# Two-deep instead of four-deep one-hot buffers in the dense-gate stage of a PEER encoder layer

### What does this kernel compute?

```python
v1, i1 = lax.top_k(s1, 16); v2, i2 = lax.top_k(s2, 16)      # 128 sub-keys each, per head
cand = (v1[..., :, None] + v2[..., None, :]).reshape(n, 8, 256)
top_s, top_c = lax.top_k(cand, 16)
e1 = take_along_axis(i1, top_c // 16); e2 = take_along_axis(i2, top_c % 16)
g = softmax(top_s)                                          # gate of expert e1 * 128 + e2
act = gelu(einsum('nhkd,nd->nhk', e_down[idx], x))
y = einsum('nhk,nhkd->nd', g * act, e_up[idx])
```

### What does the change do?

`hot2` is cut from four buffers to two, so that its index is that of `hot1`. One wait ahead of a stamp then covers all three buffers: from the third octet on, VectorE waits for the matmuls of the octet two before it (`bank_ready` 2n - 2) before it writes `hot2`. Before, `hot2` waited for the matmuls of the octet four before (2n - 6) and `mark1` for the gates of the octet two before (`gated`); ScalarE's gates had a wait of their own for the matmuls of the octet two before. Those two waits go.

```diff
-        hot2 = st.hi[:].rearrange("p s k c -> p (s k c)").rearrange("p (i n e) -> p i n e", i=4, n=OCT)
+        hot2 = st.hi[:, 0].rearrange("p k c -> p (k c)").rearrange("p (i n e) -> p i n e", i=2, n=OCT)
...
                         for k in range(4):
-                            o, slot = x // 2, 4 * (x % 2) + k
-                            last = pe.matmul(lin[:, n % 4, :].rearrange("p (e t) -> p t e", t=4)[:, k, :], hot2[:, o % 4, slot, :].bitcast(F32),
-                                             hot1[:, o % 2, slot, :], start=True, stop=True, skip_group_check=True)
+                            o, slot = x // 2 % 2, 4 * (x % 2) + k
+                            last = pe.matmul(lin[:, n % 4, :].rearrange("p (e t) -> p t e", t=4)[:, k, :], hot2[:, o, slot, :].bitcast(F32),
+                                             hot1[:, o, slot, :], start=True, stop=True, skip_group_check=True)
...
                 def gate(i, r):
                     n = i * OCTS + r
                     act.wait_ge(stamped, n + 1)
-                    if n >= 2:
-                        act.wait_ge(bank_ready, 2 * n - 2)
...
-                    if n >= 4:
-                        dve.wait_ge(bank_ready, 2 * n - 6)
+                    if n >= 2:
+                        dve.wait_ge(bank_ready, 2 * n - 2)
                     if n == 0:
                         dve.wait_ge(keys_done, 1)
-                    dve.tensor_tensor(hot2[:, r % 4], keys[:].unsqueeze(1).broadcast_to((P, OCT, NK)),
+                    dve.tensor_tensor(hot2[:, r % 2], keys[:].unsqueeze(1).broadcast_to((P, OCT, NK)),
                                       pairs[:, i, 1, OCT * r:OCT * (r + 1)].unsqueeze(2).broadcast_to((P, OCT, NK)), ALU.is_equal)
-                    if n >= 2:
-                        dve.wait_ge(gated, n - 1)
```

### What does the profiler show before the change?

The page is one execution under the profiler, slowest core; times in us unless marked ns, Lnnn a source line. Parts: engine busy times, 40 slices in busy tenths (PEclk is TensorE's granted clock), DMA queues, the critical chain, the costliest instruction groups (busy, mean ns, idle before and its releaser), DMA issues. The chain is left out here.

```text
span 2877.6 us, 37911 instructions
## 1 busy us (share of the span) xinstructions
PE 2443.0 (85%) x12865; PEld 2106.9 (73%) x12865; DVE 2256.0 (78%) x3983; ACT 1110.9 (39%) x1934; POOL 1354.5 (47%) x1054
## 2 busy tenths in 40 slices
PE   6988887379987889887973565999999999999996
PEld 5756776368775667766762564999999989999996
DVE  6445436958677687765789993999999999999998
ACT  4453434133226512332321885333333333333333
POOL 0000000523661244552454342787777777777773
PEclk9999998689998999998986988999999999999998
DMA  4624433135993477883640236999999999999996
GB/s 152 219 104 167 163 114 120 43 136 201 358 353 105 154 275 261 298 294 124 241 153 0 118 147 255 378 399 400 401 401 400 400 399 399 400 401 400 400 400 260
DMA packets 231058, 747.59 MB, mean 260 GB/s; under 512 B 20864, under 2 KB 70064, under 8 KB 214288
## 3 DMA queue, kind: packets, MB, share of 16 engines
q0 software_dynamic: 112288, 408.77, 37.3%
q1 hardware_dynamic: 118640, 337.15, 31.9%
HBM read 708.09 MB, written 37.75 MB: 259 GB/s over the span
## 5 line engine op out<-in xcount | busy, mean ns | idle before, releaser
L1903 POOL DMA_INDIRECT rows<-in_up,now x384 | 586.3, 1527 | 188.2 <-issue 93.6
L147 POOL DMA_INDIRECT row_ring<-in_down,IDX x256 | 354.7, 1385 | 494.3 <-DVE dots L135 443.9
L188 DVE TENSOR_TENSOR w_lo<-w_raw,w_hi 128x2048 fp32r<-128x2048 f32 x116 | 268.9, 2321 | 277.1 <-ACT w_hi L182 276.5
L203 PE MATMUL lin<-w_hi,T_hi 128*128 128x512 f32 x976 | 397.0, 407 | 63.2 <-DVE G L962 10.3
L2011 DVE SCALAR_TENSOR_TENSOR Y<-rows,dots,Y 128x1024 f32<-128x1024 f32 x320 | 403.9, 1275 | 13.8 <-DMA rows<-in_up,now 13.5
L204 PE MATMUL lin<-w_lo,T_hi 128*128 128x512 f32 x976 | 393.2, 403 | 0.0
L205 PE MATMUL lin<-w_hi,T_lo 128*128 128x512 f32 x976 | 392.6, 402 | 0.0
L182 ACT ACTIVATE w_hi<-w_raw 128x2048 fp32r<-128x2048 f32 x116 | 221.6, 1912 | 380.6 <-PE lin L205 359.3
L203 PE MATMUL tr<-T_hi,d_hi 128*128 128x384 f32 x1024 | 345.7, 338 | 22.8 <-DVE d_lo L1984 22.8
L205 PE MATMUL tr<-T_hi,d_lo 128*128 128x384 f32 x1024 | 345.5, 337 | 0.0
L135 DVE CUSTOM_DVE_ANT_0 row_ring<-row_ring,H 128x1024 f32<-128x1024 f32 x256 | 303.3, 1220 | 53.2 <-DMA row_ring<-in_down,IDX 47.8
(11 more groups left out here) (270 smaller groups left out, 4809.4 us busy)
## 6 DMA issues: line engine op xcount, KB each, us to landing
w_raw<-in_wall SPq DMA_DIRECT2D x116, 1024.0 KB, 5.5
raw_d<-in_downT SPq DMA_DIRECT2D x128, 512.0 KB, 16.5
raw_u<-in_up SPq DMA_DIRECT2D x128, 512.0 KB, 16.4
wd<-dense_gates SPq DMA_DIRECT2D x32, 768.0 KB, 27.7
dense_gates<-peer SPq DMA_DIRECT2D x6, 2048.0 KB, 6.2
dense_gates<-w_raw SPq DMA_DIRECT2D x6, 2048.0 KB, 6.7
rows<-in_up,now POOLq DMA_INDIRECT x384, 9.9
row_ring<-in_down,IDX POOLq DMA_INDIRECT x256, 6.9
```

The lines of the kernel that those rows point to most:

```text
L147: pool.indirect_dma_start(self.ring[:, r % self.K, :], None, self.table, bass.IndirectOffsetOnAxis(ap=self.IDX[:, r:r + 1], axis=0)).then_ ...
L188: dve.tensor_tensor(self.lo[:, h % 2], self.raw[:, h % 2], self.hi[:, h % 2].bitcast(F32), ALU.subtract).then_inc(self.lo_done, 1)
L203: pe.matmul(out, lhs[0], rhs[0], start=start, stop=False, skip_group_check=True)
L1903: pool.indirect_dma_start(rows[:, k, :], None, table, bass.IndirectOffsetOnAxis(ap=now[:, j % 2, k:k + 1], axis=0)).then_inc(rows_in[k], 16)
```

### What were the times without the change?

| | |
|---|---|
| time, median of three runs (lowest to highest) | 2872.33 us (2870.84 to 2879.45) |
| profiled execution: its time, its span | 2879.45 us, 2877.6 us |
| mean granted TensorE clock | 0.932 |
| busy: PE, PEld, DVE, ACT, POOL | 85%, 73%, 78%, 39%, 47% |
| first stamp, last unload of the dense part | 1575.18 us, 1757.27 us |

### What was predicted before the run?

VectorE and ScalarE, almost equally full, were taken to hold the dense part, VectorE's chain setting the pace at each routing round's end. 2872.3 + 3.8 us of new waits gave about 2876 us, range 2869 to 2885.

### Faster or slower?

Run time went up by 0.54%.

| | before | after |
|---|---|---|
| median of the runs (lowest to highest) | 2873.56 us (2870.84 to 2879.45, 4 runs) | 2890.02 us (2887.9 to 2891.61, 4 runs) |
| ratio | 1 | 1.0054 (95% interval 1.0036 to 1.0072) |
| profiled execution: its time, its span | 2879.45 us, 2877.6 us | 2885.13 us, 2883.3 us |
| dense part: first mark to start of the last unload | 1576.3 to 1757.3, 181.0 us | 1570.4 to 1766.6, 196.2 us |
| granted TensorE clock over the dense part | 0.89 | 0.86 |

The change made the kernel slower by 0.54%, about 16 us. The two profiled spans differ by only 5.7 us: in the trace after, the dense part is 15.2 us longer, but it happened to begin 5.9 us earlier, and what follows it was 3.6 us shorter (1116.7 us instead of 1120.3).

A forecast was written before the change was run, and what follows sets the result against it.

The forecast's parts named there:

- the size of the new wait: Interleaved octets: a stamp waits some 0.75 us for the matmuls of the octet two before, once per routing round.
- 3.8 us: Routing stage's dense part: about 5 x 0.75 us of new waits left after absorption, all on the path.
- the lag does not add from octet to octet: Interleaved octets: matmuls keep ScalarE's pace, so one wait for each of seven routing rounds, at most 5.3 us.
- the wait for the next tile's pairs absorbs most of two rounds' share: In two of seven rounds VectorE already waits about 5 us for these pairs, 10.1 us in all, absorbing most there.
- the last octets just fit: Last octets: marks would be there at 1749.14, and the gates before started at 1749.33.
- the two removed waits give back little: The two waits that the change removes were met already, so they give back little.
- The way to a slower end that was named: The wait adds at each of 41 interleaved octets: 31 us on top, 2903 us; slower by over 0.3% given 0.14.

### Why was the prediction wrong?

The forecast was a change within 0.3%, 2876 us (2869 to 2885); measured were 2890.0 us, slower by 0.54% (0.36 to 0.72%). Below, an octet is eight tokens (numbered from 0), a stamp is VectorE's writing of `hot2` and `mark1` for one octet, gates are ScalarE's writing of `hot1`, and the dense part is the stretch of 48 octets from the first mark to the start of the last unload.

- **The main cause.** With two buffers, VectorE starts a stamp only when the matmuls of the octet two before have ended. In the kernel after, TensorE is often granted the lower of its two clock levels for an octet behind one of its idle stretches, and often for the next octet too: 16 of the 48 octets took 2.5 us or more, up to 3.79, instead of 2.05. Through the new wait the delay reaches VectorE's marks, through them ScalarE's gates, and so the end of the dense part, which grew from 181.0 to 196.2 us. With unread matmuls put into TensorE's idle stretches, so that the granted clock stayed at 1.00, it took 185.0 us: 11.2 of the 15.2 us went away (of the whole kernel's 16.5 us, 7.5 stayed). The same extra matmuls in the kernel before changed nothing that can be measured (ratio 1.0006, interval 0.9993 to 1.002).
- **The step that failed** is the size of the new wait. The prediction put it at 0.75 us once in a routing round, 3.8 us in all, with an octet's matmuls at 2.05 us, which is their time at the full clock. The runs showed 24.6 us of such waits in 20 stamps and a dense part longer by 15.2 us. The trace of before already held ten octets of 2.5 us or more, which the prediction left out; this is octet 16, 3.78 us after 5.30 us of idle time:

```profile
1639.62 3.78 PE L1510 MATMUL lin<-row_ring,w_hi 128*128 128x128 f32 x16 [5.30 <-ACT row_ring L1560]
```

There the slow octets cost next to nothing: VectorE had no wait for matmuls, ScalarE's gates show none, and the unloads waited 2.4 us in the whole dense part.
- **That 3.8 us is near the 4.0 us measured with the clock held** is luck. In that trace VectorE's waits for matmuls in the first two tiles are 0.19 to 0.34 us each, and 2.3 of the 4.0 us are lost around octet 40 alone: in the kernel before, VectorE had run ahead of ScalarE there when a long mark came, and with two buffers it cannot.
- **That the lag does not add from octet to octet** held in the first two tiles with the clock held: by the first gates of the third tile that kernel had lost 1.6 us. In the kernel after it did not hold, and 8.5 us were lost by then: a late mark makes TensorE idle, slow matmuls follow the idle time, and these make a later mark late.
- **That the wait for the next tile's pairs absorbs most of two rounds' share** missed too: VectorE's waits for them only went from 10.1 to 9.6 us. ScalarE writes these pairs after its own last gates of a tile, so what it has lost by then is passed on.
- **That the last octets just fit** was right: ScalarE's gates there stay 3.29 us apart.
- **That the two removed waits give back little** fits the same rows, ScalarE's pace being 3.29 us without its second wait.
- **The way to a slower end that was named**, a wait of 0.75 us at each of the first 41 octets, whose stamps stand between routing steps (2903 us), was not what happened: VectorE waited in 20 of all 48 octets, for up to 2.9 us.

What often makes a round begin to slip is a long mark, 2.41 us where others take 0.68, beside a GpSimd instruction of 2.83 us. There are seven of them in each trace, and the marks take 45.4 us in all before and 45.9 after, so the long marks themselves are not what grew. They are not the only start: at octets 2 and 34 VectorE waits 1.24 and 1.80 us for slow matmuls that began behind 5.7 and 5.3 us of idle time at the start of a tile. That the long marks start the other slips is read from the timeline; no run leaves them out.

The trace after shows a granted clock of 0.50 from 1594 to 1597 us behind 3.10 us of idle time. The Trainium skill, "TensorE: Matmul & The Clock Gate", section "HAM oscillation — how this bites in real kernels", describes matmul groups that each start at the lower clock because TensorE idles between them; the trace agrees for this group, while the same octet in the trace of before took 2.05 us behind 2.86 us of idle time. In that section the waits are for transfers; here they come from other engines, and the slow matmuls lengthen the next wait.

What stays open: the 1.4 us of the dense part that ScalarE's waits do not explain (15.2 less 13.8), which part `hot2`'s own 1.13 us has in each wait, and how far the length of the dense part varies from one execution to the next, as each kernel has one trace.

### What carries over to other kernels?

Before a buffer ring is made shorter, take the producer's lead from the slowest instance of the consumer in the trace, not from the typical one: here two buffers cost 15.2 us of the dense part, 4.0 us of them even with the clock held, and three cost none (ratio 0.9993, interval 0.9982 to 1.0004). Look for TensorE's slow groups behind its idle stretches first; an engine that newly waits for matmuls pays for them. Where a wait has to stay, put the work that doesn't need it ahead of it: with `hot2` left four deep and only `mark1` behind the wait, the dense part grew by 2.9 us, the kernel's median by 5.2 us.

### What did the runs show of the hardware?

An octet's matmuls took 2.05 us at a granted clock of 1.00. In the kernel after, octets that began behind idle stretches of 3.1 to 5.7 us took 2.5 to 3.8 us, and octets at a granted clock of 0.50 throughout took 3.78 us. In the kernel before, one octet behind 2.65 us of idle time took 3.78 us, and one behind 2.86 us took 2.05. Matmuls of the identity that nothing reads, 1.95 us for eight, were put into the idle stretches, two to sixteen at a time; with them the clock stood at 1.00 over 183 us, where it was 0.86 without them over the dense part. They shortened the dense part by 11.2 us in the kernel in which VectorE waits for the matmuls, and left it as it was in the other (181.0 and 180.8 us).

A mark of 0.68 us took 2.40 to 2.41 us each of the seven times that it started 0.97 us after GpSimd's `pick` product had begun, and ended 0.55 us after that product; the product took 2.83 us then, and 1.91 us the last time before the dense part, when no mark met it.
